# Value rows of an expert layer gathered as 8 tokens by 16 experts and weighed on four column groups

**Trace summary.** One profiled execution on the slowest core, in us unless ns is written; L12 is line 12 of the kernel. 1 busy time (PEld: TensorE's weight loads), 2 busy tenths in 40 slices (PEclk: granted clock), 3 DMA queues, 4 the chain that ended last, 5 costly groups with the idle time before them and its releaser, 6 DMA issues.

```text
span 3981.9 us, 35759 instructions
## 1 busy us (share of the span) xinstructions
PE 3139.9 (79%) x10446; PEld 1798.9 (45%) x10446; DVE 2903.4 (73%) x6586; ACT 672.8 (17%) x1883; POOL 2237.0 (56%) x2189
## 2 busy tenths in 40 slices
PE   6788999899988897979897666588877755566666
PEld 3575767655544554654453343345444521122222
DVE  1235655677798776678798877768768888888897
ACT  1111121311022210321002221111111200100111
POOL 0012333555566664656666665466557677777775
PEclk9899989999988998989997788789988887788888
DMA  7889788999999998999999999999999999999998
GB/s 257 269 307 339 251 311 309 394 383 407 360 366 368 393 380 332 396 397 403 407 369 375 330 367 369 352 375 390 399 343 406 398 411 409 405 402 409 409 366 321
DMA packets 557276, 1456.72 MB, mean 366 GB/s; under 512 B 51586, under 2 KB 265474, under 8 KB 557058
## 3 DMA queue, kind: packets, MB, share of 16 engines
q0 software_dynamic: 313648, 1142.49, 74.3%
q1 hardware_dynamic: 203956, 267.83, 19.7%
q10 hardware_dynamic: 39480, 44.12, 3.2%
HBM read 1420.69 MB, written 33.57 MB: 365 GB/s over the span
## 4 chain that ended last, share of the span: by engine, by line
DMA 17%; PE 11%; POOL 10%; DVE 8%; issue 5%; SPq 2%; ACT 1%; ACTq 0%; DVEq 0%; POOLq 0%
DMA peer_vring<-in_expert_v,peer_idx 13%; POOL peer_uring L898 5%; POOL peer_vring L908 5%; PE peer_psA L1309 5%; DMA peer_uring<-in_expert_u,peer_idx 2%; DVE peer_uring L2108 2%; DVE peer_acc L2124 2%; DMA peer_w<-keys_turned 1%; PE peer_psB L1222 1%; PE peer_psB L1200 1%; PE peer_psB L1280 1%; SPq L199 1%; PE peer_psB L1092 1%; DMA peer_arena<-in_x_prompt 1%; PE peer_psB L1251 0%
## 5 line engine op out<-in xcount | busy, mean ns | idle before, releaser
L908 POOL DMA_INDIRECT peer_vring<-in_expert_v,peer_idx x1088 | 1112.9, 1023 | 1053.1 <-PE peer_psA L1309 772.9
L1309 PE MATMUL peer_psA<-peer_vring,peer_diag 128*128 128x512 f32 x2336 | 1306.1, 697 | 493.7 <-DMA peer_vring<-in_expert_v,peer_idx 323.5
L2108 DVE CUSTOM_DVE_ANT_0 peer_uring<-peer_uring,peer_psH 128x1024 f32<-128x1024 f32 x1088 | 1318.0, 1212 | 306.6 <-DMA peer_uring<-in_expert_u,peer_idx 301.6
L898 POOL DMA_INDIRECT peer_uring<-in_expert_u,peer_idx x1088 | 1118.4, 1028 | 499.7 <-issue 298.0
L1309 PEld LDWEIGHTS peer_psA<-peer_vring,peer_diag 128*128 128x128 f32 x2336 | 479.7, 219 | 1138.8 <-issue 955.5
L2124 DVE SCALAR_TENSOR_TENSOR peer_acc<-peer_vring,peer_coef,peer_acc 128x1024 f32<-128x1024 f32 x495 | 636.1, 1285 | 89.6 <-DMA peer_vring<-in_expert_v,peer_idx 82.8
L1280 PE MATMUL peer_psB<-peer_w,peer_hT 128*128 128x256 f32 x1152 | 285.5, 405 | 42.1 <-DMA peer_w<-in_w_query 41.3
L1092 PE MATMUL peer_psB<-peer_w,peer_hT 128*128 128x384 f32 (+1 forms) x864 | 291.6, 492 | 1.3 <-issue 0.7
L1280 PEld LDWEIGHTS peer_psB<-peer_w,peer_hT 128*128 128x128 f32 x1152 | 235.7, 207 | 106.0 <-DMA peer_w<-in_w_query 46.1
L1200 PE MATMUL peer_psB<-peer_hT,peer_w 128*128 128x128 f32 (+3 forms) x1152 | 273.3, 396 | 0.5 <-ACT peer_arena L1362 0.5
L1222 PE MATMUL peer_psB<-peer_hT,peer_w 128*128 128x128 f32 (+3 forms) x1024 | 244.7, 398 | 0.0
(11 more groups left out here) (216 smaller groups left out, 2715.5 us busy)
## 6 DMA issues: line engine op xcount, KB each, us to landing
peer_w<-in_w_in SPq DMA_DIRECT2D x64, 1536.0 KB, 16.2
peer_w<-in_w_query SPq DMA_DIRECT2D x32, 1024.0 KB, 17.1
peer_w<-in_w_ada SPq DMA_DIRECT2D x16, 1536.0 KB, 10.8
peer_uring<-in_expert_u,peer_idx POOLq DMA_INDIRECT x1088, 10.4
peer_vring<-in_expert_v,peer_idx POOLq DMA_INDIRECT x1088, 10.3
peer_w<-in_w_o SPq DMA_DIRECT2D x8, 1536.0 KB, 17.8
peer_w<-in_w_conv_o SPq DMA_DIRECT2D x8, 1152.0 KB, 6.5
peer_arena<-mod_rows SPq DMA_DIRECT2D x18, 512.0 KB
```

The source lines that it names most:

```text
L898: pool.indirect_dma_start(out=uring[:, r % U, :], out_offset=None, in_=io["expert_u"], in_offset=bass.IndirectOffsetOnAxis(ap=idx[:, s % 4 ...
L908: pool.indirect_dma_start(out=vring[:, r % V, :], out_offset=None, in_=io["expert_v"], in_offset=bass.IndirectOffsetOnAxis(ap=idx[:, s % 4 ...
L1309: last = pe.matmul(psA[:, c * 512:(c + 1) * 512], diag[:, a % DG, :], vring[:, r % V, c * 512:(c + 1) * 512], start=first, stop=False, ski ...
L2108: dve.tensor_tensor_reduce(uring[:, r % U, :], uring[:, r % U, :], psH[:], 1.0, 0.0, ALU.mult, ALU.add, act_[:, k:k + 1]).then_inc(u_used, 1)
```

**Timings so far.**

| | before |
|---|---|
| time, median of 3 (lowest to highest) | 3985.73 us (3984.68 to 3985.87) |
| the profiled execution: its time, its span | 3983.74 us, 3981.9 us |
| TensorE matmul busy | 3139.9 us (79%) |
| VectorE busy | 2903.4 us (73%) |
| ScalarE busy | 672.8 us (17%) |
| GpSimd busy | 2237.0 us (56%) |
| moved by DMA | 1456.72 MB, mean 366 GB/s |
| of that the gathers' queue | 1142.49 MB, 74.3% of 16 engines' span |

**Task.**

```python
def block(xb):                      # 128 tokens
    q = (xb @ w_query).reshape(PEER_BLOCK, PEER_HEADS, 2, half)
    s1 = jnp.einsum('thd,kd->thk', q[:, :, 0], sub_keys[0])
    s2 = jnp.einsum('thd,kd->thk', q[:, :, 1], sub_keys[1])
    v1, i1 = lax.top_k(s1, PEER_TOPK)
    v2, i2 = lax.top_k(s2, PEER_TOPK)
    ...
    top_s, top_pos = lax.top_k(cand, PEER_TOPK)
    eidx = jnp.take_along_axis(cidx, top_pos, axis=-1)
    gate = jax.nn.softmax(top_s, axis=-1)
    act = jnp.einsum('td,thkd->thk', xb, expert_u[eidx])
    coef = (gate * jax.nn.gelu(act)).astype(xb.dtype)
    return jnp.einsum('thk,thkd->td', coef, expert_v[eidx])
```

**Modification.** A value slot no longer holds one expert of 128 tokens but all 16 experts of 8 tokens (8 experts of 16 tokens in the sample tile). For this the job's indices are spread to a 128 by 128 matrix on VectorE, turned by one small matmul and copied by ScalarE; the coefficients go the same way, and VectorE makes one 128 by 512 stationary matrix for each job (`stat`). A slot is then weighed with 32 columns of it, which write one of four partition quarters of PSUM. Four slots, one for each quarter (two for each of two quarters in the sample tile), are weighed together once all four have landed, and their ring buffers come free together. VectorE adds no rows, and ScalarE writes no diagonals. The small matmuls take a PSUM bank, so the background has three banks, not four; attention items that need four banks copy the first to SBUF before the exponential.

```diff
-NB = 4
+NB = 3
...
-def on_vector(s, k):
-    return k in ((1, 3, 5, 7, 9, 11, 13, 15) if s < WINDOW else (2, 5, 8, 11, 14))
...
+def slots_of(s):
+
+    return (0, 4, 8, 12, 1, 5, 9, 13, 2, 6, 10, 14, 3, 7, 11, 15) if width(s) == TOPK else (0, 2, 1, 3, 4, 6, 5, 7)
+
+
+def group_of(s, g):
+
+    return g // 4 if width(s) == TOPK else g % 4 // 2
...
             def gather_v(s, k):
                 r = rows_before(s) + k
-                if r - V in on_pe:
-                    pool.wait_ge(v_weighed, on_pe[r - V] + 1)
-                if r - V in on_dve:
-                    pool.wait_ge(v_added, on_dve[r - V] + 1)
+                if r >= V:
+                    pool.wait_ge(v_weighed, (r - V) // 4 + 1)
+                g = slots_of(s)[k]
                 pool.indirect_dma_start(
                     out=vring[:, r % V, :], out_offset=None, in_=io["expert_v"],
-                    in_offset=bass.IndirectOffsetOnAxis(ap=idx[:, s % 4, k:k + 1], axis=0)).then_inc(v_in[r % V], 16)
+                    in_offset=bass.IndirectOffsetOnAxis(ap=idx_v[:, s % 4, g:g + 1], axis=0)).then_inc(v_in[r % V], 16)
...
-            def weigh(r):
-
-                t = tile_of_row(r)
-                a = on_pe[r]
-                first = r == rows_before(t * HEADS)
-                if first and t:
-                    pe.wait_ge(gated if t - 1 == PS else summed, t)
-                pe.wait_ge(diag_set, a + 1)
-                pe.wait_ge(v_in[r % V], 16 * (r // V + 1))
+            def turn_idx(s):
+
+                pe.wait_ge(lay_in, 16)
+                pe.wait_ge(idx_widened, s + 1)
+                if s >= 2:
+                    pe.wait_ge(stat_set, s - 1)
+                E = width(s)
+                pe.matmul(psC[:, s % 2, 0:E], idx_wide[:], by_slot[E < TOPK], start=True, stop=True).then_inc(idx_turned, 1)
+
+            def turn_coef(s):
+
+                pe.wait_ge(coef_widened, s + 1)
+                pe.wait_ge(idx_kept, min(s + 2, JOBS))
+                E = width(s)
+                pe.matmul(psC[:, 2 + s % 2, 0:E], coef_wide[:], by_slot[E < TOPK], start=True, stop=True).then_inc(coef_turned, 1)
+
+            def weigh(s, b):
+
+                t, r0, slots = s // HEADS, rows_before(s) + 4 * b, slots_of(s)[4 * b:4 * b + 4]
+                if b == 0:
+                    pe.wait_ge(stat_set, s + 1)
+                    if t and s % HEADS == 0:
+                        pe.wait_ge(gated, t)
+                for r in range(r0, r0 + 4):
+                    pe.wait_ge(v_in[r % V], 16 * (r // V + 1))
                 for c in range(2):
-                    last = pe.matmul(psA[:, c * 512:(c + 1) * 512], diag[:, a % DG, :],
-                                     vring[:, r % V, c * 512:(c + 1) * 512], start=first, stop=False,
-                                     skip_group_check=True)
+                    for i, g in enumerate(slots):
+                        q = group_of(s, g)
+                        first = s % HEADS == 0 and b == 0 and q not in [group_of(s, g2) for g2 in slots[:i]]
+                        last = pe.matmul(psA[32 * q:32 * q + 32, c * 512:(c + 1) * 512], stat[:, s % 2, 32 * g:32 * g + 32],
+                                         vring[:, (r0 + i) % V, c * 512:(c + 1) * 512], start=first, stop=False,
+                                         skip_group_check=True)
                 last.then_inc(v_weighed, 1)
...
-                rows = [r for r in range(rows_before(max(s - 1, 0)), rows_before(s)) if r in on_pe]
+                if s < JOBS:
+                    turn_idx(s)
                 pace.up_to(limit(s, 0))
-                for i, r in enumerate(rows):
-                    weigh(r)
-                    pace.up_to(limit(s, min(0.9, (i + 3) / len(rows))))
-            pe.wait_ge(summed, NT)
-            for c in range(2):
-                for i in range(2):
-                    last = pe.matmul(psA[0:NS, c * 512:(c + 1) * 512], ident[:, i * NS:(i + 1) * NS],
-                                     acc[:, c * 512:(c + 1) * 512], start=(i == 0), stop=(i == 1))
-            last.then_inc(folded, 1)
+                if s:
+                    turn_coef(s - 1)
+                    pace.up_to(limit(s, 0.25))
+                    for b in range(width(s - 1) // 4):
+                        weigh(s - 1, b)
+                        pace.up_to(limit(s, min(0.9, (b + 2) / (width(s - 1) // 4))))
+                else:
+                    pace.up_to(limit(s, 0.9))
...
+                    raw = n_b > NB
+                    if raw:
+                        key = ("s", g, it, 0)
+                        yield number[key]
+                        if it >= 2:
+                            wait_filled(act, ("t", g, it - 2, banks_of(g, it - 2) - 1))
+                        wait_filled(act, key)
+                        act.activation(prob[:, it % 2, 0:512], bank(key), ACT.Copy).then_inc(out_of(key), 1)
                     yield number["s", g, it, n_b - 1]
                     act.wait_ge(negated, q + 1)
                     if it >= 2:
                         wait_filled(act, ("t", g, it - 2, banks_of(g, it - 2) - 1))
-                    for b in range(n_b):
+                    if raw:
+                        wait_emptied(act, ("s", g, it, 0))
+                        act.activation(prob[:, it % 2, 0:512], prob[:, it % 2, 0:512], ACT.Exp,
+                                       bias=nm[:, it % 2:it % 2 + 1], scale=SCALE,
+                                       accum_out=den[:, it % 2, 0:1]).then_inc(raw_exp, 1)
+                        act.wait_ge(raw_exp, raw_items.index((g, it)) + 1)
...
-            def spread(s):
-                act.wait_ge(coef_set, s + 1)
-                for k in range(width(s)):
-                    r = rows_before(s) + k
-                    if r in on_pe:
-                        a = on_pe[r]
-                        if a >= DG:
-                            act.wait_ge(v_weighed, a - DG + 1)
-                        act.activation(diag[:, a % DG, :], ident[:], ACT.Copy,
-                                       scale=coef[:, s % 4, k:k + 1]).then_inc(diag_set, 1)
+            def keep_idx(s):
+                E = width(s)
+                act.wait_ge(idx_turned, s + 1)
+                if s >= 4:
+                    act.wait_ge(v_weighed, weighed_before(s - 3))
+                act.activation(idx_v[:, s % 4, 0:E], psC[:, s % 2, 0:E], ACT.Copy).then_inc(idx_kept, 1)
...
+                dve.tensor_copy(idx[:, j % 4, 0:E], idx_f[:, 0:E]).then_inc(named, 1)
+                if j:
+                    dve.wait_ge(idx_turned, j)
+                widen(idx_wide, idx_f, E).then_inc(idx_widened, 1)
...
+            def widen(dst, src, E):
+
+                n_t = P // E
+                view = dst[:].rearrange("p (i k) -> p i k", k=E)
+                return dve.tensor_tensor(view, src[:, 0:E].unsqueeze(1).broadcast_to([P, n_t, E]),
+                                         by_token[E < TOPK].unsqueeze(2).broadcast_to([P, n_t, E]), ALU.mult)
+
+            def set_stat(s):
+
+                E = width(s)
+                per = (TOPK // 4, 2)[E < TOPK]
+                dve.wait_ge(coef_turned, s + 1)
+                if s >= 2:
+                    dve.wait_ge(v_weighed, weighed_before(s - 1))
+                shape = [P, E // per, per, 32]
+                src = psC[:, 2 + s % 2, 0:E].rearrange("p (q j) -> p q j", j=per)
+                dve.tensor_tensor(stat[:, s % 2, 0:32 * E].rearrange("p (q j c) -> p q j c", j=per, c=32),
+                                  src.unsqueeze(3).broadcast_to(shape),
+                                  by_column[E < TOPK].unsqueeze(1).broadcast_to(shape), ALU.mult).then_inc(stat_set, 1)
...
-            def add_row(s, k):
-
-                r = rows_before(s) + k
-                a, t = on_dve[r], s // HEADS
-                c = coef[:, s % 4, k:k + 1]
-                dve.wait_ge(v_in[r % V], 16 * (r // V + 1))
-                dve.wait_ge(coef_set, s + 1)
-                if a == added_before(t * HEADS):
-                    if t:
-                        dve.wait_ge(f_squared, t)
-                    dve.tensor_scalar(acc[:], vring[:, r % V, :], c, None, ALU.mult).then_inc(v_added, 1)
-                else:
-                    dve.wait_ge(v_added, a)
-                    dve.scalar_tensor_tensor(out=acc[:], in0=vring[:, r % V, :], scalar=c, in1=acc[:],
-                                             op0=ALU.mult, op1=ALU.add).then_inc(v_added, 1)
...
-                dve.tensor_tensor(coef[:, s % 4, 0:E], g1[:, 0:E], gates[:, s % 2, 0:E], ALU.mult).then_inc(coef_set, 1)
+                link(dve.tensor_tensor(coef[:, 0:E], g1[:, 0:E], gates[:, s % 2, 0:E], ALU.mult))
+                link.wait()
+                if s:
+                    dve.wait_ge(coef_turned, s)
+                widen(coef_wide, coef, E).then_inc(coef_widened, 1)
...
-                    if s and k < width(s - 1) and on_vector(s - 1, k):
-                        add_row(s - 1, k)
```

(93 more changed lines are left out.)

**Effect.** Run time went up by 1.3%.

The changed kernel takes 4036.86 us (median of 4 runs, 4030.04 to 4040.94) against 3985.8 us for the kernel before, timed beside it (4 runs). The ratio is 1.0131 with a 95% interval of 1.0118 to 1.0144: about 51 us slower. The profiled execution has a span of 4028.2 us, against 3981.9 us.

What follows compares the result with a forecast made beforehand. From about 800 us on transfers were taken to bound the kernel, before that TensorE. The sum was 3986 - 45 (middle) - 30 (first 800 us) + 20 (bursts, third bank) = 3931, so about 3935 us, range 3850 to 4030.

Steps and rivals of the forecast that it cites:

- the stage without background can't get shorter: Tail without background work: transfers bound it at DMA share 1.02 and 404 GB/s; same bytes, so no time saved.
- The column groups run side by side: Weighing on TensorE: four column groups overlap, so 2176 matmuls cost 544 times 697 ns, 379 us.
- The rival that was given as the strongest way to be slower: Weighing on TensorE: column groups don't overlap, 1517 us, 211 us more; kernel ends near 4050 us; slower overall had chance 0.25.
- two small matmuls: New work in each job: two small transposing matmuls, given no size.
- 400 to 600 us of weighing on TensorE: Weighing of value rows over the whole kernel: falls from 1306.1 us to 400 to 600 us.
- The middle gives back 45 us: 1000 to 3200 us, where GpSimd stood 497.8 us for TensorE's weighing: some 2% of 2200 us comes back, 45 us.
- the first 800 us give 30: Before 800 us, where TensorE is the limit: 30 us of weighing saved on the path.
- 63 us: Before 800 us: half of some 90 value rows weighed on TensorE, two matmuls of 0.7 us each, 63 us.
- VectorE loses 636.1 us of additions: Work leaving VectorE: 495 additions, 636.1 us, with no separate gain in the sum.
- 20 us for bursts and the third bank: Loss of 20 us: bursts need four landed rows and return half the ring behind a quarter job of background; three banks.

**Why the prediction was wrong.**

The prediction was 3935 us, faster; the kernel took 4036.86 us, slower by 51 us and outside its range of 3850 to 4030. The main cause of the measured outcome is an order in VectorE's program: the stationary matrix of a job, the operand with which TensorE weighs its value rows, is written only after the fifth dot product of the next job. With it written after the second, and nothing else changed, the kernel took 3977.73 us, 59 us less, against 3983.89 us for the kernel before timed beside it. The way goes over the ring: until the matrix is there no value row can be weighed, no ring buffer comes free, GpSimd stands at the full ring, and gathers are issued late. In the stage without background (3200 to 3760 us) the DMA engines moved 399 GB/s instead of 407, and 405 with the matrix early.

Point by point:

- *From about 800 us on the transfers bound the kernel, and the stage without background can't get shorter.* It did not get shorter, it got longer; and 524 us less of VectorE's work in the kernel before gave only some 17 us. The prediction took "can't get shorter" as "stays", and checked only the bytes, not whether the gathers would still be issued as early. Jobs 56 to 71 took 512 us instead of 482.
- *The column groups run side by side.* They do (numbers below). The rival that was given as the strongest way to be slower, groups one after the other, did not happen. The strongest real way, a new wait between coefficients and weighing, was not in the prediction at all; its code was in the diff. This is the step that failed: of the new chain (spread, turn, write the matrix) the prediction named only two small matmuls and gave them no price, and it did not ask at what place VectorE comes to the matrix. That place cost 59 us.
- *400 to 600 us of weighing on TensorE, instead of 1306.1.* It was 801.7 us. At the high clock 256 bursts of 1.92 us and the sample tile's 16 of 3.63 us would be 550 us, in the range; but many ran at 3.64 us: between 3400 and 3600 us the granted clock was 0.59 where it had been 0.81, with TensorE busy 68.62 us and not 117.94. The count was misread too: the 2336 instructions of before were four to a row, not two, and the 2176 became 4352. And the 697 ns by which the prediction multiplied is the mean length of instructions that overlap; 1306.1 us over 2336 are 559 ns of busy time each, so its way of counting should have given 608 us (a quarter of 4352, times 559 ns) and not 379, and 2433 us, not 1517, for groups one after the other. None of this made the loss.
- *The middle gives back 45 us and the first 800 us give 30.* The early gain came, the middle's did not. At job 6 (836 us) the changed kernel was 13 us ahead of the one before, and the kernel before with only the third bank taken was 11 us behind it: 24 us, near the 30. That is in part luck, since the 30 was about half of 63 us that counted two instructions a row. By job 8 the changed kernel's lead was gone (1 us), while with the matrix early it stayed (7 and 5 us). From job 8 to job 56, with the matrix early, the lead over the kernel before grew from 5 to 17 us, against 45 for the middle, and 6 us are left in the medians at the end; these are differences of single profiles, of which some 9 us can be chance. The 45 us rested on taking GpSimd's 497.8 us of standing for TensorE (1000 to 3200 us) as time of which a part could be won. With the matrix early it still stood 588.0 us in that stretch, in a kernel that was faster, and the DMA engines moved 378 GB/s where they had moved 376. The gathers' issuer stands at a full ring in the faster kernel too.
- *VectorE loses 636.1 us of additions.* The prediction gave that no price of its own. It is worth some 17 us: with the additions cut to 8 columns in the kernel before, that took 3965.45 against 3982.78 us.
- *20 us for bursts and the third bank.* The bank alone, taken from the background of the kernel before, cost 14 us (3998.33 against 3983.89 us). Weighing and returning rows in twos rather than fours did not help (4069.99 us with the late matrix, 3986.42 with the early one). But it also costs TensorE time (1111.0 us of weighing instead of 801.7 with the late matrix), so what bursts of four cost by themselves is not shown.

As a rough sum of things measured apart: 17 us gained from VectorE, 14 lost to the bank, 59 lost to the late matrix, 56 us slower; measured 51. The rest, what lighter weighing on TensorE gives less what bursts and the new order of the rows in the gathers cost, is then a gain of some 5 us. None of its parts was measured apart, and the spread of the runs is as large.

**What to carry to other kernels.**

When a step is moved to another engine, ask at which point of that engine's program it stands and what the instructions ahead of it wait for: here 0.69 us of work a job, placed behind five dot products rather than two, each paced by its own transfer, cost 59 us of time. In a loop bound by transfers, whatever stands between a buffer's landing and its release takes from the ring, so write the operand that frees the buffers first. And a wait at a full ring need not be time to be won: look at the DMA share and GB/s of that stretch before pricing it.

**What the runs showed of the hardware.**

Four column groups of TensorE overlapped fully here, with float32. In the kernel before, one value row (four matmul instructions of 128 columns of weights) took this at the high clock:

```profile
3414.76 1.95 PE L1309 MATMUL peer_psA<-peer_vring,peer_diag 128*128 128x512 f32 x4 [1.63 <-DMA peer_vring<-in_expert_v,peer_idx]
```

and in the changed kernel a burst of four rows, 16 instructions on four groups, took this:

```profile
1506.49 1.92 PE L1334 MATMUL peer_psA<-peer_vring,peer_stat 128*32 128x512 f32 x16
```

That is four rows in the time of one. In the sample tile, where the four slots share two groups, the same 16 instructions took 3.63 us at the least. The Trainium skill, "TensorEngine Tiling (Array Packing)", Theoretical Speedup, states up to 4x for a dimension of at most 32; this trace agrees, with 1.92 us against four times 1.95.

With TensorE less busy the granted clock was lower: in the stage without background (3200 to 3800 us) TensorE was busy 358.56 us of 600 before and 226.24 after, and the granted clock, taken over 200 us each, was 0.76 to 0.87 before and 0.59 to 0.62 after. The changed kernel's burst at 3418.12 us, with a granted clock of 0.50 (1.2 GHz), took 3.64 us, and the one at 1506.49 us, with 1.00 (2.4 GHz), 1.92 us. The kernel with the matrix written early had as low a clock there (0.60 from 3200 to 3760 us) and still ended a little before the kernel of before (3977.73 against 3983.89 us).

GpSimd's gather instructions are shorter when VectorE adds no long rows. They took 1023 and 1028 ns on average (v and u) in the kernel before, and 956 and 952 ns in the same kernel with only the additions cut to 8 columns. Why is not shown.

With gathers of 512 KB each, several in flight, the DMA engines moved 401 to 409 GB/s from 3200 to 3800 us of the kernel before. The Trainium skill, "DMA: Bandwidth & Descriptors", Bandwidth, lists 341 GB/s for a transfer of 1 MB and 425 GB/s for one of 16 MB, both issued from GpSimd; the trace's rate, with many gathers queued, lies near the larger one.
